# Hybrid decoder step on eight cores: new piece lengths and doubled level ends in the placing of attention pieces

**Profiler page.** How to read it: one execution, slowest core, us unless ns; L and a number is a source line. 1 busy time by engine, 2 the same in 40 slices (tenths; PEclk the granted TensorE clock), 3 DMA queues, 4 the chain that set the end, 5 groups by cost and what they waited for, 6 DMA issues and landing times. The chain is left out here.

```text
span 756.4 us, 15174 instructions; the slowest of 8 cores (726.3 to 756.4 us)
## 1 busy us (share of the span) xinstructions
PE 689.4 (91%) x6622; PEld 563.4 (74%) x6622; DVE 317.2 (42%) x701; ACT 162.8 (22%) x305; POOL 82.9 (11%) x158
## 2 busy tenths in 40 slices
PE   2699999999898999899999889899897899999996
PEld 2578787789564764776567658667687899999996
DVE  4827345655596531542463353424313343333002
ACT  6413122110343221221023202212211211111001
POOL 1210010100280244001000000000000011111000
PEclk9899999999855999699999999999958988888887
DMA  8511111121220122213000000000039987799100
GB/s 265 167 64 57 56 57 56 57 83 39 57 63 1 35 80 79 85 55 110 11 2 3 1 2 3 2 2 2 1 101 321 353 247 235 230 286 319 43 1 31
DMA packets 20266, 69.19 MB, mean 91 GB/s; under 512 B 3624, under 2 KB 4491, under 8 KB 20201
## 3 DMA queue, kind: packets, MB, share of 16 engines
q1 hardware_dynamic: 17513, 59.31, 24.7%
q0 software_dynamic: 2688, 8.92, 3.8%
HBM read 67.21 MB, written 1.01 MB: 90 GB/s over the span
## 5 line engine op out<-in xcount | busy, mean ns | idle before, releaser
L1966 PE MATMUL bank<-ffn_in,ffn_w 128*128 128x140 f32 (+1 forms) x704 | 100.5, 316 | 1.9 <-DVE ffn_in L2096 1.9
L1966 PEld LDWEIGHTS bank<-ffn_in,ffn_w 128*128 128x128 f32 x704 | 100.3, 222 | 2.1 <-DVE ffn_in L2096 2.1
L243 PE MATMUL bank<-normed_hi,w_in_hi 128*128 128x344 f32 x240 | 81.1, 338 | 20.4 <-DVE w_in_lo L857 10.8
L245 PE MATMUL bank<-normed_lo,w_in_hi 128*128 128x344 f32 x240 | 78.2, 326 | 0.0
L244 PE MATMUL bank<-normed_hi,w_in_lo 128*128 128x344 f32 x240 | 78.1, 326 | 0.0
L243 PEld LDWEIGHTS bank<-normed_hi,w_in_hi 128*128 128x128 f32 x240 | 46.3, 193 | 30.6 <-DVE normed_lo L1020 11.4
L1966 PE MATMUL bank<-inner,ffn_w 128*128 128x138 f32 x352 | 50.0, 316 | 0.0
L1966 PEld LDWEIGHTS bank<-inner,ffn_w 128*128 128x128 f32 x352 | 49.9, 223 | 0.0
L244 PEld LDWEIGHTS bank<-normed_hi,w_in_lo 128*128 128x128 f32 x240 | 46.4, 193 | 0.0
L245 PEld LDWEIGHTS bank<-normed_lo,w_in_hi 128*128 128x128 f32 x240 | 46.4, 193 | 0.0
L2020 POOL TENSOR_SCALAR gate_rows<-gate_rows,constants 128x2 f32<-128x2 f32 x22 | 6.3, 288 | 324.5 <-ACT gate_rows L1996 324.5
(11 more groups left out here) (298 smaller groups left out, 1079.7 us busy)
## 6 DMA issues: line engine op xcount, KB each, us to landing
ffn_w<-in_w_up SPq DMA_DIRECT2D x44, 512.0 KB, 5.6
ffn_w<-in_w_down SPq DMA_DIRECT2D x16, 704.0 KB, 6.3
w_in_raw<-in_w_in SPq DMA_DIRECT2D x21, 512.0 KB, 5.5
xT_raw<-in_xT SPq DMA_DIRECT2D x8, 516.0 KB, 11.9
ffn_w<-in_w_out SPq DMA_DIRECT2D x8, 512.0 KB, 11.2
constants<-in_c_const SPq DMA_DIRECT2D x1, 631.5 KB, 16.0
residual<-in_x_own SPq DMA_DIRECT2D x1, 560.0 KB, 9.7
out_y<-y_out SPq DMA_DIRECT2D x2, 276.0 KB, 2.1
```

The source lines that it names most:

```text
L243: pe.matmul(out, w[0], x[0], start=first, stop=False)
L245: return pe.matmul(out, w[0], x[1], start=False, stop=last)
L1966: last = pe.matmul(bank[:, 0:n], w[:, k], v, start=(k == 0 and half == 0), stop=(k == blocks_of(x) - 1 and (kind != "down" or half == 1)))
```

**Timings so far.**

| what | value |
|---|---|
| measured, median of 3 | 754.64 us (753.8 to 756.96) |
| profiled execution, its own time | 758.62 us |
| its span on the slowest core (core 1) | 756.4 us, granted TensorE clock 0.899 |
| spans of the other cores | 726.3 to 754.7 us |
| TensorE busy over the span | 689.4 us (91%) |
| VectorE, ScalarE, GpSimd busy | 317.2, 162.8, 82.9 us |
| recurrence stage, 245 to 558 us: TensorE busy | 287.40 of 313.00 us, granted clock 0.95 |
| of it 290 to 322 us: TensorE busy | 27.47 of 32.00 us, granted clock 0.79 |
| of it 364 to 522 us: TensorE busy | 144.28 of 158.00 us, granted clock 0.99 |

**Reference program.**

```python
def step(S, inp):                      # RWKV-7, per head, S is [value, key]
    r_t, w_t, k_t, v_t, a_t, b_t = inp
    sa = jnp.einsum('bhij,bhj->bhi', S, a_t)
    S = S * w_t[:, :, None, :] + sa[..., None] * b_t[:, :, None, :] + v_t[..., None] * k_t[:, :, None, :]
    return S, jnp.einsum('bhij,bhj->bhi', S, r_t)
...
# latent attention, decode; the prompt's has a causal mask and no past
pr = jax.nn.softmax(jnp.concatenate([s_past, s_new], axis=-1), axis=-1)
o_lat = (jnp.einsum('bhql,blc->bqhc', pr[..., :L], ckv_past.astype(f32))
         + jnp.einsum('bhqk,bkc->bqhc', pr[..., L:], ckv.astype(f32)))
```

**Change tried.** Seven kinds of piece get other lengths, and each end of an inverse's level stands twice in the list of places. The pieces, their order and the products stay.

```diff
         PARTS = {"d_scores": 3, "d_values": 2, "scores": 3, "values": 2}
-        LENGTH = {"norm": 0, "exp": 0, "d_sums": 1, "d_turn": 1, "turn": 1.5}
+        LENGTH = {"norm": 0, "exp": 0, "d_sums": 0.5, "d_turn": 0.5, "turn": 1.6, "d_new": 1, "d_top": 0.5, "d_spread": 0.5,
+                  "d_fold": 1, "d_values": 1.6}
         pieces = [(what, it, g, x) for what, it, g in side for x in range(PARTS.get(what, 1))]
         chained = [n for n, o in enumerate(all_ops) if o[1] in ("R", "U", "W", "S")]
         level_ends = [number[level[-1]] for i in range(1, SAMPLE, 2) for level in levels(i)]
         level_ends += [number[level[-1]] for level in levels(SAMPLE)]
-        places = sorted(set(chained + level_ends + [op(i, "NQ") for i in range(TT)]))
+        places = sorted(chained + level_ends + level_ends + [op(i, "NQ") for i in range(TT)])
         whole = sum(LENGTH.get(piece[0], 2) for piece in pieces)
         beside, done = {}, 0
         for piece in pieces:
             beside.setdefault(places[int(done * len(places) / whole)], []).append(piece)
             done += LENGTH.get(piece[0], 2)
```

**Forecast.** In the recurrence stage TensorE runs a fixed list of products, so only waits and clock could change: 1 + 1 + 1 = 3 us more, less about 1 us, gave 754.6 + 2 = 756.6 us; predicted 756.5 us, range 748 to 763.

**After the run.** Run time went up by 3.2%.

The kernel with the change takes 779.75 us (median of 4 runs, 777.41 to 785.29) against 755.45 us of the kernel before (4 runs, 753.8 to 756.96). The ratio is 1.0323, with a 95% interval of 1.0255 to 1.0391: slower by 3.2%. A ratio leaves out runs in which one die is over 1% longer than the other at a lower clock, and runs over 1.5% above the kernel's fastest; where hardly any are left, the median and range of all runs are given instead.

What follows compares the result with a forecast made beforehand.

Steps and rivals of the forecast that it cites:

- Only waits and clock can change: Recurrence stage on TensorE: pieces and products stay the same, only places move, so the sum holds nothing but waits and clock.
- Some 3 us more of waits: TensorE's waits in the recurrence: 1 us each for the decode softmax, gathered rows and the chain, 3 us in sum.
- The wait for the decode maximum: Decode softmax: less work separates its steps, so this 1.79 us wait and one of 1.35 us grow by 1 us together.
- gathered rows: TensorE's waits for rows of value pieces: pieces come closer together, which may double 1.6 us, about 1 us more.
- The chained product behind VectorE's addition: Chain after the product with the state: about a third of the score-piece filling goes, 1 us left in the likely sum.
- The range given for the chain: Chain waits: 0.2 us at a tenth of some 26 to 34 edges up to all, given as 1 to 5 us.
- Less about 1 us, because a shorter softmax shortens its half-clock stretch: Decode softmax in the recurrence: a shorter softmax should shorten its stretch at half clock, about 1 us back.
- The levels' products need no more cover: Products at level ends: TensorE hardly stands behind them, so the doubled places there give nothing back.
- The other side named: Compressed softmax keeps TensorE dense, the low-clock stretch largely goes, double places absorb hidden waits: 748 us; chance of faster 0.32.

**Why the prediction was wrong.**

The forecast was 756.5 us (748 to 763), about the time before; the kernel took 779.75 us, 3.2% more. **The main cause is TensorE's clock in the recurrence stage.** Between the first traces it is granted at 0.86 to 0.89 instead of 0.93 to 0.95 on cores without halts. Between one such core of each, at 0.89 and 0.95, the same products took 14.3 us longer (302.86 against 288.61 us busy), while idle time grew by 1.1 us. It is shown by filling: with 54 useless products in five waits, and no wait removed, the stage of a core went from 338.8 us at 0.87 to 316.0 us at 0.96, beside the change on the same chip. For the time of the whole kernel the filling shows nothing yet: 773.46 us (764.60 to 801.72) against 777.25 us.

- **"Only waits and clock can change": right.** The products are the same (4259 or 4260 recorded entries in the stage, before and after), and the stage is the only one that grew.
- **Some 3 us more of waits: too much, and the wrong thing to count.** Idle time grew by 1.1 us. The wait for the decode maximum grew from 1.79 to 2.79 us and that ahead of the first fold from 1.35 to 1.53 us, as forecast; gathered rows, for which 1 us more was allowed, cost 2.0 instead of 1.6 us. The chained product behind VectorE's addition waited 5.3 instead of 0.8 us where 1 us more was allowed, and waits for normalised weights rose from 8.3 to 9.4 us; waits for turned weights fell from 4.3 to 1.4 us, which was not seen. (The range given for the chain, 0.2 us at a tenth to all of 26 to 34 edges, comes to 0.5 to 6.8 us and not to 1 to 5; the 4.5 us that came lie in both.) What counted is how the idle time is cut: the longest waits of the softmax, the chain and the weights rose from 1.8, 0.8 and 1.7 us to 2.8, 2.6 and 2.0 us. Length alone does not decide, as one of the new half-clock stretches stands behind 1.71 us, a length that the kernel before has too.
- **"Less about 1 us, because a shorter softmax shortens its half-clock stretch": the step that failed, in sign and size.** The stretch grew from 13.6 to 20.5 us, and three of about 10 us came up that were not there: behind a 2.63 us wait in the chain, and behind waits of 1.71 and 2.02 us for normalised weights. A 2 us wait was priced at 2 us; it cost 2 us and, by an estimate from these stretches, up to 5 us more, as 10 us of work at half clock take the place of 5. The Trainium skill, "TensorE: Matmul & The Clock Gate", Part 1, calls the throttled clock the default state and says that activity lifts it. The filled waits agree: activity without any use held 2.4 GHz where the change had 1.2 GHz. Activity did not lift the clock at once here, as with the change TensorE was busy without a break in three stretches of 10.2 to 10.3 us at 1.2 GHz.
- **"The levels' products need no more cover": right, as TensorE stood at none of them in either trace without halts, but no price was put on what they get.** The doubled ends alone made the kernel 2.0% slower (784.81 against 770.97 us), the lengths alone 0.6% (775.23 us). A piece given to a level's end is taken from a chained product, or lands with its VectorE work in front of one: with the doubled ends alone TensorE stood 2.36 us ahead of a chained product and ran 17 us at half clock, though its idle time in the stage was 25.9 us against 26.95 us before.
- **Left out: halts on one die.** In every trace TensorE halts inside runs of equal products on one die, and the slowest core is often there. They were there before (336 to 338 us of stage against 315 to 321 us), so the change did not bring them, but such cores took 357 to 368 us with it: of 30.2 us between one of each, some 21 us are busy time at a clock of 0.84 instead of 0.91, and 9 us idle time. How much of that idle time is the change's stays open. Where both kernels halted on the same die, four runs of the change took 778.53 to 796.13 us (median 788.03) and 13 of the kernel before 761.17 to 768.03 us (764.76); ten more of the kernel before spread wider, 756.67 to 805.52 us, about a median of 768.68 us.
- **Left out too: which core is slowest.** Before it was one without halts, whose last stage ran at a clock of 0.81 (195.9 us, 170 to 172 us on six others). After it is a halting one with a last stage of 170.2 us, so of the 52.1 us between their recurrence stages 19.8 us show in the spans. The 24.3 us measured lie within the 19 to 31 us by which the stage of halting cores grew.
- **The other side named** (a softmax so dense that the low clock goes) is what the filled kernel showed in the stage (a clock of 1.00 through the softmax, folds of four in 0.60 instead of 1.11 us), but by added work and not by the change.

Moving eleven pieces so that the long waits come apart gave a ratio of 1.0165 (1.0037 to 1.0292): a wait of 1.76 us now stood at a chained product, with 10 us at half clock behind it.

**What to carry to other kernels.**

When work is moved about under a TensorE that is 90% busy, do not add up idle time alone: look for the longest single waits, and read the granted clock in the 10 to 20 us behind each, on several cores, as behind one and the same wait one core ran no half clock and another 27 us of it. A piece that fills one wait also brings its VectorE or ScalarE work, and that can stand in front of the next chained product. A placement rule by counts moves every later piece, so try its parts one at a time: here one part cost 2.0% and the other 0.6%.

**What the runs showed of the hardware.**

- On core 4 with the change, single waits of 1.7 to 2.8 us were followed by 10 to 20 us at 1.2 GHz, and in three of these four stretches TensorE was fully busy. Not every such wait was: 1.84 us at 438 us of the trace were not, and 1.71 us at 500 us were. Nor does one wait always cost the same: 1.71 us at 439 to 442 us in the kernel before were followed by no half clock on one core, by 3.4 us of it on another, and by 27.3 us on a third, on another chip.
- Halts of up to 1.7 us inside runs of equal products come on all four cores of one die, and hardly ever on the other. All traces taken on one chip have them on the same die, whatever the kernel (four on die 0 on one chip, two on die 1 on each of two more). The records name nothing that they wait for, and what causes them was not tried.
- The last stage ran at a clock of 0.81 and took 195.9 us on cores 0 and 1 in the first trace of the kernel before, and 170 to 172 us at 0.95 on the other six. The Trainium skill, "TensorE: Matmul & The Clock Gate", Part 1, tells of a peak-current limit of 13/16 that takes a whole die once three of its cores run dense matmuls; the level agrees, 0.81 from 610 to 750 us on core 1, but here two cores of a die had it and two had not, and the measurement decides.
